# B's maximum subtracted on GpSimd, one exponential for four heads, sums on VectorE, A's last products on GpSimd

## The diff under test

In branch B, GpSimd subtracts each head's maximum in place (`pool_b_shift`), and ScalarE then takes the exponential of four heads at once, without scale, bias or accumulator. VectorE sums the four heads by one `tensor_reduce`. GpSimd normalises by four `tensor_scalar` in place of one `tensor_tensor`. In branch A, the two last products of a group (`dve_a_post`) move from VectorE to GpSimd (`pool_a_post`), with a semaphore of their own. GpSimd's list interleaves the three by round.

```diff
@@ pool_program
-            for n in range(NT):
-                for hb in range(2):
-                    pool_b_norm(e, n, hb)
+            for m in range(nM + 3):
+                if m < nM:
+                    pool_b_shift(e, m // 8, m % 8)
+                if m >= 8 and m % 8 == 5:
+                    pool_a_post(e, m // 8 - 1)
+                if m < 6 or m % 4 != 2:
+                    continue
+                n, hb = (m - 6) // 8, (m - 6) // 4 % 2
+                pool_b_norm(e, n, hb)
...
@@ pool_b_norm
-            e.tensor_tensor(out=P4[hb][:, :, jsl], in0=s4[hb][:, :, jsl], in1=den[:, i0:i0 + 4].unsqueeze(2).broadcast_to([128, 4, 128 * (c1 - c0)]),
-                            op=ALU.mult).then_inc(s_bn, 1)
+            for h in range(4):
+                e.tensor_scalar(out=P4[hb][:, h, jsl], in0=s4[hb][:, h, jsl], scalar1=den[:, i0 + h:i0 + h + 1], scalar2=1.0,
+                                op0=ALU.mult, op1=ALU.mult).then_inc(s_bn, 1)
+
+        def pool_b_shift(e, n, h):
+            c0, c1 = keys(n)
+            t = s4[h // 4][:, h % 4, 128 * c0:128 * c1]
+            e.wait_ge(s_ttr, 8 * n + h + 1)
+            e.tensor_scalar(out=t, in0=t, scalar1=-1.0, scalar2=nm[:, 8 * n + h:8 * n + h + 1], op0=ALU.mult, op1=ALU.add).then_inc(s_bsh, 1)
+
+        def pool_a_post(e, g):
+            hp, qc = g // 4, g % 4
+            qsl = slice(qc * 512, (qc + 1) * 512)
+            e.wait_ge(s_ap, 4 * g + 4)
+            e.wait_ge(s_gt, gate_number[("ga", hp, qc)] + 1)
+            e.tensor_tensor(out=Rs, in0=Rs, in1=GT[:, hp, qsl], op=ALU.mult).then_inc(s_pp, 1)
+            e.wait_ge(s_pp, 2 * g + 1)
+            e.tensor_tensor(out=GT[:, hp, qsl], in0=Os, in1=Rs, op=ALU.mult).then_inc(s_pp, 1)
@@ act_program
+                if m >= 4 and m % 4 == 0:
+                    act_b_exp(e, (m - 4) // 8, (m - 4) // 4 % 2)
                 if m >= 1:
-                    act_b_exp(e, (m - 1) // 8, (m - 1) % 8)
@@ act_b_exp
-            e.wait_ge(s_ttr, 8 * n + h + 1)
-            e.activation(out=t, in_=t, func=AF.Exp, scale=-1.0, bias=nm[:, 8 * n + h:8 * n + h + 1], accum_out=den[:, 8 * n + h:8 * n + h + 1]).then_inc(s_bex, 1)
-            if h % 4 == 3:
-                i0 = 8 * n + h - 3
-                e.wait_ge(s_bts, 2 * n + h // 4 + 1)
-                e.activation(out=es[:, i0:i0 + 4], in_=es[:, i0:i0 + 4], func=AF.Exp).then_inc(s_bes, 1)
+            t = s4[hb][:, :, 128 * c0:128 * c1]
+            i0 = 8 * n + 4 * hb
+            e.wait_ge(s_bts, k + 1)
+            e.activation(out=es[:, i0:i0 + 4], in_=es[:, i0:i0 + 4], func=AF.Exp).then_inc(s_bes, 1)
+            e.wait_ge(s_bsh, 4 * k + 4)
+            e.activation(out=t, in_=t, func=AF.Exp).then_inc(s_bex, 1)
@@ dve_program
-                if G >= 1 and k8 == 4:
-                    dve_a_post(e, G - 1)
@@ dve_a_copy
             if g >= 1:
-                e.wait_ge(s_ap, 6 * g)
+                e.wait_ge(s_pp, 2 * g)
@@ dve_b_den
-            e.wait_ge(s_bex, 4 * k + 4)
+            e.wait_ge(s_bex, k + 1)
+            e.tensor_reduce(out=den[:, i0:i0 + 4], in_=s4[hb][:, :, 128 * c0:128 * c1], axis=AX.X, op=ALU.add).then_inc(s_bden, 1)
+            e.wait_ge(s_bden, 2 * k + 1)
             e.wait_ge(s_bes, k + 1)
             e.tensor_tensor(out=den[:, i0:i0 + 4], in0=den[:, i0:i0 + 4], in1=es[:, i0:i0 + 4], op=ALU.add).then_inc(s_bden, 1)
```

More of the change, by code:

```diff
@@ L244, in build_program @@
         s_bden, s_br, s_bn, s_bpv, s_bo = sem("s_bden"), sem("s_br"), sem("s_bn"), sem("s_bpv"), sem("s_bo")
-        s_bp0 = sem("s_bp0")
+        s_bp0, s_bsh, s_pp = sem("s_bp0"), sem("s_bsh"), sem("s_pp")
         s_y, s_ysq, s_yln, s_yrstd, s_yt, s_yadd = sem("s_y"), sem("s_ysq"), sem("s_yln"), sem("s_yrstd"), sem("s_yt"), sem("s_yadd")
@@ L343, in sp_program @@
                 for hb in range(2):
-                    e.wait_ge(s_bn, 2 * n + hb + 1)
+                    e.wait_ge(s_bn, 4 * (2 * n + hb) + 4)
                     if n == 0:
@@ L396, in pool_program @@
                     e.dma_start(out=wslot[SLOT_GA[i]], in_=win_v[:, :, 1536 + i * 128:1664 + i * 128]).then_inc(d_slot[SLOT_GA[i]], 16)
-            for n in range(NT):
-                for hb in range(2):
-                    pool_b_norm(e, n, hb)
+            for m in range(nM + 3):
[7 more added lines that the diff above has]
+                pool_b_norm(e, n, hb)
+                if hb == 0:
+                    continue
                 if n == 4:
@@ L415, in pool_program @@
                         e.dma_start(out=woslot[SLOT_WO[ch]], in_=wout_v[:, ch, :]).then_inc(d_wo[ch], 16)
+            pool_a_post(e, 15)
         def pool_rope(e, r):
@@ L677, in pe_out @@
             if tb % 4 == 0:
-                e.wait_ge(s_ap, 6 * (13 + tb // 4))
+                e.wait_ge(s_pp, 2 * (13 + tb // 4))
             e.wait_ge(s_bo, tb + 1)
@@ L790, in act_tanh, with act_b_exp @@
             e.activation(out=etmp[g % 2], in_=xg[g % 2], func=AF.Tanh, scale=0.5).then_inc(s_tanh, 1)
-        def act_b_exp(e, n, h):
+        def act_b_exp(e, n, hb):
             c0, c1 = keys(n)
-            jsl = slice(128 * c0, 128 * c1)
-            t = s4[h // 4][:, h % 4, jsl]
-            e.wait_ge(s_ttr, 8 * n + h + 1)
-            e.activation(out=t, in_=t, func=AF.Exp, scale=-1.0, bias=nm[:, 8 * n + h:8 * n + h + 1], accum_out=den[:, 8 * n + h:8 * n + h + 1]).then_inc(s_bex, 1)
-            if h % 4 == 3:
-                i0 = 8 * n + h - 3
-                e.wait_ge(s_bts, 2 * n + h // 4 + 1)
-                e.activation(out=es[:, i0:i0 + 4], in_=es[:, i0:i0 + 4], func=AF.Exp).then_inc(s_bes, 1)
+            k = 2 * n + hb
+            t = s4[hb][:, :, 128 * c0:128 * c1]
[4 more added lines that the diff above has]
+            e.activation(out=t, in_=t, func=AF.Exp).then_inc(s_bex, 1)
         def dve_program(e):
@@ L951, in dve_a_recip @@
             e.reciprocal(out=Rs[:, qsl], in_=Rs[:, qsl]).then_inc(s_ap, 1)
[L953 to L960, removed]
         def dve_feat(e, k, j, nt):
@@ L997, in dve_b_scores @@
             if n >= 1 and h % 4 == 0:
-                e.wait_ge(s_bn, 2 * (n - 1) + hb + 1)
+                e.wait_ge(s_bn, 4 * (2 * (n - 1) + hb) + 4)
             e.tensor_tensor_reduce(out=s4[hb][:, h % 4, jsl], in0=bank(7)[:, 0:128 * (c1 - c0)], in1=BT[:, h, jsl], scale=-0.125,
@@ L1006, in dve_b_den @@
         def dve_b_den(e, n, hb):
+            c0, c1 = keys(n)
             i0 = 8 * n + 4 * hb
             k = 2 * n + hb
-            e.wait_ge(s_bex, 4 * k + 4)
+            e.wait_ge(s_bex, k + 1)
+            e.tensor_reduce(out=den[:, i0:i0 + 4], in_=s4[hb][:, :, 128 * c0:128 * c1], axis=AX.X, op=ALU.add).then_inc(s_bden, 1)
+            e.wait_ge(s_bden, 2 * k + 1)
             e.wait_ge(s_bes, k + 1)
             e.tensor_tensor(out=den[:, i0:i0 + 4], in0=den[:, i0:i0 + 4], in1=es[:, i0:i0 + 4], op=ALU.add).then_inc(s_bden, 1)
-            e.wait_ge(s_bden, k + 1)
+            e.wait_ge(s_bden, 2 * k + 2)
             e.reciprocal(out=den[:, i0:i0 + 4], in_=den[:, i0:i0 + 4]).then_inc(s_br, 1)
```

## What the kernel has to compute

```python
def window_attention(q, k, v, rel_table, sink):
    ...
    s = jnp.einsum('bnqkgd,bnskd->bnkgqs', qb, kb,
                   preferred_element_type=jnp.float32) * scale + bias
    s = jnp.where(valid[None, :, None, None], s, MASK_VALUE)
    sk = sink.astype(jnp.float32).reshape(Hkv, G)[None, None, :, :, None, None]
    m = jnp.maximum(jnp.max(s, axis=-1, keepdims=True), sk)
    e = jnp.exp(s - m)
    p = e / (jnp.sum(e, axis=-1, keepdims=True) + jnp.exp(sk - m))
    o = jnp.einsum('bnkgqs,bnskd->bnqkgd', p.astype(v.dtype), vb)
...
    oa = global_attention(qa, ka, va) * jax.nn.silu(ga)
    ob = window_attention(qb, kb, vb, rel_table, sink_b[l]) * jax.nn.silu(gb)
    y = jnp.concatenate([oa, ob], axis=-1) @ w_out[l]
    x = x + gate[:, None, :] * rms_norm(y, g_post[l])
```

## The kernel as it stood

| | |
|---|---|
| Time, median of 3 runs | 632.23 us |
| The profiled execution: time, and span of its slowest core | 631.7 us, 630.2 us |
| TensorE (PE) busy | 477.3 us, 76% |
| ScalarE (ACT) busy | 418.0 us, 66% |
| VectorE (DVE) busy | 372.6 us, 59% |
| GpSimd (POOL) busy | 151.5 us, 24% |

### Its profile

One profiled execution on the slowest core, in us unless ns is written; L12 is line 12 of the kernel. 1 busy time (PEld: TensorE's weight loads), 2 busy tenths in 40 slices (PEclk: granted clock), 3 DMA queues, 4 the chain that ended last, 5 costly groups with the idle time before them and its releaser, 6 DMA issues.

```text
span 630.2 us, 10513 instructions; the slowest of 8 cores (623.2 to 630.2 us)
## 1 busy us (share of the span) xinstructions
PE 477.3 (76%) x2968; PEld 192.2 (30%) x3014; DVE 372.6 (59%) x728; ACT 418.0 (66%) x736; POOL 151.5 (24%) x94
## 2 busy tenths in 40 slices
PE   0302987979358988898898888898898189787995
PEld 0101444534113333233333333333333023233442
DVE  1604789761015666666686676676665257665766
ACT  2120445333258999999999999999989178953442
POOL 6400343356001131221411311313123111420000
PEclk9999988889779999999999999999999689999998
DMA  7999922128911112121321122221243921278886
GB/s 167 170 242 194 211 47 59 26 60 157 176 36 26 27 25 51 27 47 30 44 50 27 29 48 27 44 34 27 50 61 59 153 32 27 33 110 267 291 291 244
DMA packets 87187, 58.69 MB, mean 93 GB/s; under 512 B 66858, under 2 KB 78890, under 8 KB 87132
## 3 DMA queue, kind: packets, MB, share of 16 engines
q1 hardware_dynamic: 63996, 44.29, 27.4%
q0 software_dynamic: 23136, 13.73, 17.8%
HBM read 48.12 MB, written 10.50 MB: 93 GB/s over the span
## 4 chain that ended last, share of the span: by engine, by line
PE 44%; DMA 16%; DVE 13%; ACT 11%; issue 9%; SPq 4%; POOL 1%; DVEq 0%; POOLq 0%; ACTq 0%
PE psum L634 10%; ACT big L783 9%; DMA big<-w_ada 8%; PE psum L586 7%; PE psum L600 7%; PE psum L686 7%; PE psum L602 5%; DMA big<-big 4%; PE psum L532 3%; SPq L374 2%; PE psum L662 2%; DMA big<-scr 2%; DVE big L999 2%; DVE big L898 2%; DMA big<-b_gate 2%
## 5 line engine op out<-in xcount | busy, mean ns | idle before, releaser
L783 ACT ACTIVATE big<-psum 128x1024 bf16<-128x1024 f32 x256 | 247.1, 1020 | 8.4 <-PE psum L587 7.3
L439 POOL TENSOR_TENSOR big<-big 128x1536 bf16<-128x1536 f32 (+1 forms) x32 | 84.4, 2639 | 266.2 <-DVE big L1013 266.2
L999 DVE CUSTOM_DVE_ANT_0 big<-psum,big 128x384 f32<-128x384 f32 (+1 forms) x128 | 75.9, 593 | 80.9 <-PE psum L662 61.6
L586 PE MATMUL psum<-big 64*128 64x512 bf16 x256 | 84.7, 383 | 37.7 <-ACT big L783 35.8
L600 PE MATMUL psum<-big 128*64 128x512 bf16 x256 | 101.1, 395 | 5.2 <-DVE big L945 4.3
L601 PE MATMUL psum<-big 128*64 128x512 bf16 x256 | 101.6, 397 | 0.0
L797 ACT ACTIVATE big<-big 128x384 f32<-128x384 f32 (+1 forms) x128 | 77.4, 605 | 32.7 <-DVE big L999 32.1
L603 PE MATMUL psum<-big 128*64 128x512 bf16 x256 | 98.5, 385 | 0.0
L602 PE MATMUL psum<-big 128*64 128x512 bf16 x256 | 98.5, 385 | 0.0
L634 PE MATMUL psum<-big 128*128 128x512 bf16 x321 | 85.9, 386 | 5.0 <-issue 4.3
L587 PE MATMUL psum<-big 64*128 64x512 bf16 x256 | 86.0, 388 | 0.0
(11 more groups left out here) (110 smaller groups left out, 667.4 us busy)
## 6 DMA issues: line engine op xcount, KB each, us to landing
big<-x SPq DMA_DIRECT2D x32, 512.0 KB, 7.3
out<-big SPq DMA_DIRECT2D x16, 512.0 KB, 4.8
big<-w_ada POOLq DMA_DIRECT2D x6, 1024.0 KB, 22.8
big<-w_in POOLq DMA_DIRECT2D x13, 256.0 KB, 26.6
big<-big SPq DMA_DIRECT2D x80, 32.0 KB, 1.9
scr<-row SPq DMA_DIRECT2D x1, 2048.0 KB
big<-w_out POOLq DMA_DIRECT2D x8, 256.0 KB, 9.5
big<-scr SPq DMA_DIRECT2D x1, 1536.0 KB, 12.7
```

Source lines behind the costliest of these rows:

```text
L439: e.tensor_tensor(out=P4[hb][:, :, jsl], in0=s4[hb][:, :, jsl], in1=den[:, i0:i0 + 4].unsqueeze(2).broadcast_to([128, 4, 128 * (c1 - c0)]) ...
L586: e.matmul(bank(sL), QKA[lo, 4, ksl], QKA[lo, hp, qsl], start=True, stop=True)
L783: e.activation(out=PT[i % 4], in_=psum[:, sL:sL + 2, :], func=AF.Exp, scale=0.125).then_inc(s_exp, 1)
L999: e.tensor_tensor_reduce(out=s4[hb][:, h % 4, jsl], in0=bank(7)[:, 0:128 * (c1 - c0)], in1=BT[:, h, jsl], scale=-0.125, scalar=nsink[:, h: ...
```

## Forecast, written ahead of the run

The prediction took ScalarE and TensorE to bound the kernel in turns. Of 2.2 us freed per group, TensorE's cap left about 1.3 us, 20 us over sixteen groups, giving 613 us with a range of 596 to 636.

## Measured

The kernel now needs 14.6% more time.

The changed kernel takes 725.1 us (median of four runs, 721.5 to 725.7); the kernel before takes 631.9 us on the same chip. The ratio is 1.146 (95% interval 1.143 to 1.148): 93 us slower, where 613 us was forecast. All times here are medians of executions in the chip's faster state; one of the later kernels had a single execution in its slower state (675.9 us), which is left out.

A forecast was written before the change was run, and what follows sets the result against it.

The forecast's parts named there:

- The work taken from ScalarE: ScalarE, each group: eight times 0.60 us out, two 128x1536 exponentials of 1.3 us in; 2.2 us freed, 35 us in all.
- That this work was worth time: Middle-stage groups: of 2.2 us freed on ScalarE, about 1.3 us a group shortens the time, 20 us in all.
- a cap on part of the gain: TensorE, nearly full in six of eight rounds with projection matmuls; only rounds without them shrink by their whole share.
- some 14 us in a group, which fits: GpSimd: products about 1.4 us each, eight shifts and eight norms, 0.7 us or less per norm; some 14 us a group.
- its way to the slower side: GpSimd one-head operations over 1 us; fourth shift late behind norms, ScalarE waits over 2.5 us twice a group; about 650 us.
- stays below the bound: VectorE: two products out, two sums of some 2 us in; plus 2.7 us, to about 19 of 23 us a group.
- a round with over 4 us of VectorE work: VectorE, one round: over 4 us of work may delay a score's reduction and with it TensorE; no size given.

## Looking back

### Why the prediction was wrong

The time was forecast at 613 us, 19 us faster; it is 725 us, 93 us slower. The main cause is order, not load: on GpSimd the four norms (2.27 us) stand ahead of the shift of the fourth head, and ScalarE's single exponential for four heads waits for exactly that shift. With only the norms put behind the shift, and one small load issued earlier for that, the kernel took 665.7 us, and a group of eight rounds went from 29.11 to 25.40 us (before the change: 23.05). The second cause is VectorE's new sum: with that left out as well, and plain copies for the transposing DMAs, the kernel took 634.4 us and a group 23.58 us. So of the 6.06 us that a group grew, 3.7 go with the place of the norms and 1.8 more with the sum, taken away in this order, and 0.5 is left unexplained. No kernel had the sum alone taken away.

**The work taken from ScalarE.** Forecast: 35 us of busy time. Measured: 29 us (418.0 to 388.9), the exponential of 128x1536 taking 1.48 us where 1.3 was estimated, which makes up the difference (32 times 0.18 us). This was right in kind.

**That this work was worth time.** Forecast: 1.3 us of the 2.2 us freed in each group, 20 us in all. The 1.3 was not worked out: two rounds of eight without projections would give 0.55 us. This step failed too. The items listed for ScalarE in a group of about 23 us come to 21.6 us (eight rounds of 2.41, three tanh of 0.63, two small exponentials of 0.21), and ScalarE was busy 21.2 of 23.05 us: some 1.8 us of each group were not its own. In the kernel with the norms behind the shift and no sum, ScalarE has 232 us of work in twelve groups against 255 before, and a group takes 23.58 us against 23.05. ScalarE waits there 28 us more for what TensorE makes: 14.2 us against 2.4 for A's scores, and 30.8 against 14.7 for the copies of the projections. The forecast read the 22.9 of 24 us that ScalarE was busy before as a bound, and took TensorE, busy 21.9 us in the same stretch, for a cap on part of the gain. That TensorE allowed no gain at all fits these waits, but no run changed TensorE's work, so it is not shown.

**GpSimd: "some 14 us in a group, which fits".** The sum was about right: 143 us of busy time in twelve groups, 12 us each, of 29. The conclusion was the step that failed, and it failed first of all: it put the wait of ScalarE for GpSimd at nothing, and the runs showed 43.5 us of it in twelve groups, 3.6 in each. An engine that puts its work into the middle of another's chain must be asked what stands in front of each item in its list, not how full it is. The forecast had described this very queue as its way to the slower side, but tied it to one-head operations of over 1 us. They took 0.58 us, and the queue came nevertheless: at one place the fourth maximum ended at 400.27 us, its shift began at 402.04 us, and ScalarE waited 1.87 us. Four norms of 0.57 us, started 0.5 us before the maximum is ready, are enough. The price of that way was wrong too: two waits of 2.5 us in each of sixteen groups are 80 us, and it was put at about 650 us for the kernel, some 18 us above the time before. The Trainium skill, GPSIMD Engine Reference, section 4.1 "Engine selection", says that operations with one input run at about line rate on GpSimd; the trace agrees: 128 more columns cost the shift 0.11 us (0.48 us at 256, 0.59 us at 384), 0.8 ns a column, where VectorE's sum took 1.69 us for 1536, 1.1 ns a column. So speed was not the trouble.

**The lump.** The forecast did not price that one exponential of 1.48 us follows the wait, so that 3.4 us pass without one of A's exponentials. Its cost depends on the queue: 2.3 us in a group with the norms ahead (29.11 against 26.78 with one exponential per head), nothing on balance with the norms behind (25.40 against 25.75).

**VectorE: stays below the bound.** True of the total (212.6 us busy in 349), and the forecast even saw a round with over 4 us of VectorE work that might delay a maximum and with it TensorE, but gave it no price. It did: the sum and what follows it held VectorE 2.3 us ahead of the next maximum, and TensorE stood 1.8 us at the place looked at. Over twelve groups TensorE waited 15.8 us for maxima, and not at all before the change or with the sum left out.

**The clock.** TensorE's granted clock over the twelve groups is 0.96 of full speed against 1.00 before. At one place TensorE had stood idle for 2.62 us up to 334.1 us, and from 334.7 to 338.1 us it ran at 1.2 GHz, the lower of its two levels; matmuls there took 0.63 us where the same ones took 0.38 us at full clock. With the norms behind the shift the clock is 0.98. By an estimate from the 0.96, the lower clock withheld some 14 of the 349 us, 1.2 us in a group. How much of the 93 us passes through it was not separated.

### What to carry to other kernels

When work moves to an idle engine, check its list item by item: what stands ahead of the item that another engine waits for, and is that thing itself waiting for something? Ask also what holds up the engine that feeds the list, for bunched inputs make the queue. Put what nobody awaits (here the norms) behind what somebody awaits (the shift). Batching four small operations into one saves their fixed cost (1.48 us here against four times 0.51 without an accumulator), but makes all four wait for the last input and then holds the engine for the whole batch. Before spending on relief of the busiest engine, ask whether the second busiest lets the time fall: here ScalarE lost 22 us of work in twelve groups and the group did not get shorter.

### What the runs showed of the hardware

A few GpSimd operations took much longer than the others of their kind. The shift of 128x384 has a median of 0.586 us, and two of 112 took 1.10 and 1.17 us; A's last product takes 1.27 us, and three of 16 took 1.75. Timeline view of the kernel after, at one such place:

```profile
330.41 1.10 POOL L456 TENSOR_SCALAR big<-big 128x384 f32<-128x384 f32 x1
330.44 0.63 DVE L990 SCALAR_TENSOR_TENSOR big<-big 128x512 bf16<-128x512 f32 x1
...
331.61 1.48 ACT L826 ACTIVATE big<-big 128x1536 f32<-128x1536 f32 x1 [2.96 <-POOL big L456]
```

The shift took 1.10 us while VectorE ran an operation with two inputs from SBUF (L990); the next one took 0.58 us. All five long operations began within 0.11 us of that same VectorE operation; the thirteen shifts that it met more than 0.4 us after their start kept their usual time. This would fit a shared way to the memory that one of the two engines holds for a while. The Trainium skill, SBUF — State Buffer, section "SBUF: two separate sides", describes such an exclusive lock for a VectorE operation with two SBUF inputs against GpSimd; the trace agrees at this place, where the shift took 0.51 us longer and VectorE's 0.63 us did not grow, but which of the two began first is within 0.03 us, and no run here isolates it. VectorE's own durations did not grow on average (the maximum: 593 ns before, 583 ns after), so this was no main cause.
